# One GLU unit and the last token transposes ahead of the q units, and a mix stage on tokens scaled by their norm alone

**Trace summary.** How to read it: one execution, slowest core, us unless ns; L and a number is a source line. 1 busy time by engine, 2 the same in 40 slices (tenths; PEclk the granted TensorE clock), 3 DMA queues, 4 the chain that set the end, 5 groups by cost and what they waited for, 6 DMA issues and landing times. The chain is left out here.

```text
span 891.8 us, 7880 instructions; the slowest of 8 cores (870.2 to 891.8 us)
## 1 busy us (share of the span) xinstructions
PE 701.5 (79%) x2637; PEld 440.1 (49%) x2637; DVE 579.5 (65%) x1400; ACT 209.5 (23%) x404; POOL 213.6 (24%) x187
## 2 busy tenths in 40 slices
PE   6788969999999499979983887867676676666664
PEld 1267958888885388858762342424242322222221
DVE  1374448889893896388849767666666576655553
ACT  2365112112113210488632020202020201000001
POOL 0011220807051000000004433333333243323310
PEclk9999888889989689998897899999999999999997
DMA  8991755464557962388959999999999999999992
GB/s 259 346 296 62 263 195 200 162 214 157 187 202 214 298 228 89 128 297 256 341 196 260 333 341 347 331 335 339 341 334 336 344 338 338 339 337 342 340 327 108
DMA packets 38120, 238.47 MB, mean 267 GB/s; under 512 B 6304, under 2 KB 6720, under 8 KB 11584
## 3 DMA queue, kind: packets, MB, share of 16 engines
q0 software_dynamic: 19008, 134.23, 44.4%
q1 hardware_dynamic: 17872, 98.48, 33.2%
q10 hardware_dynamic: 1200, 5.26, 2.0%
HBM read 237.39 MB, written 0.56 MB: 267 GB/s over the span
## 5 line engine op out<-in xcount | busy, mean ns | idle before, releaser
L1771 PE MATMUL pr_acc<-pr_row,pr_diagonal 128*128 128x512 f32 x512 | 256.9, 630 | 127.4 <-DVE pr_diagonal L1708 120.9
L1557 POOL DMA_INDIRECT pr_row<-in_experts,pr_expert x124 | 131.1, 1057 | 431.0 <-PE pr_acc L1771 216.2
L1771 PEld LDWEIGHTS pr_acc<-pr_row,pr_diagonal 128*128 128x128 f32 x512 | 90.0, 194 | 290.4 <-DVE pr_diagonal L1708 214.8
L1698 DVE SCALAR_TENSOR_TENSOR pr_row<-pr_row,h 128x1024 f32<-128x1024 f32 x128 | 156.7, 1224 | 99.6 <-DMA pr_row<-in_experts,pr_expert 98.8
L1541 ACT ACTIVATE pr_acts<-pr_dots 128x1 f32<-128x1 f32 x128 | 25.9, 202 | 306.3 <-DVE pr_row L1698 306.3
L1708 DVE TENSOR_SCALAR pr_diagonal<-ident,pr_acts,pr_gates 128x128 f32<-128x128 f32 x128 | 49.7, 388 | 36.7 <-ACT pr_acts L1541 36.2
L348 DVE SCALAR_TENSOR_TENSOR conv<-padded,taps,conv 128x128 f32<-128x128 f32 x240 | 65.9, 351 | 0.0
L213 DVE TENSOR_TENSOR st_lo<-st_raw,st_hi 128x1024 fp32r<-128x1024 f32 x38 | 48.1, 1289 | 20.4 <-ACT st_hi L203 20.3
L203 ACT ACTIVATE st_hi<-st_raw 128x1024 fp32r<-128x1024 f32 x42 | 43.2, 1055 | 72.9 <-DMA st_raw<-in_w_k 40.5
L268 PE MATMUL at_k_bank<-h_hi,st_hi 128*128 128x512 f32 x128 | 54.5, 426 | 1.0 <-DVE st_lo L213 1.0
L269 PE MATMUL at_k_bank<-h_lo,st_hi 128*128 128x512 f32 x128 | 52.8, 413 | 0.0
(11 more groups left out here) (287 smaller groups left out, 998.8 us busy)
## 6 DMA issues: line engine op xcount, KB each, us to landing
st_raw<-in_w_mod_late SPq DMA_DIRECT2D x16, 1024.0 KB, 8.7
mod_space<-in_w_mod SPq DMA_DIRECT2D x8, 1024.0 KB, 18.6
st_raw<-in_w_glu SPq DMA_DIRECT2D x8, 1024.0 KB, 6.0
st_raw<-in_w_query SPq DMA_DIRECT2D x6, 1024.0 KB, 11.0
st_raw<-in_w_k SPq DMA_DIRECT2D x4, 1024.0 KB, 7.3
st_raw<-in_w_q SPq DMA_DIRECT2D x4, 1024.0 KB, 15.6
st_raw<-in_w_g SPq DMA_DIRECT2D x4, 1024.0 KB, 6.2
st_raw<-in_w_v SPq DMA_DIRECT2D x4, 1024.0 KB, 10.9
```

Of the source, the lines that this page charges most:

```text
L1557: nc.gpsimd.indirect_dma_start(rows[at % RING], None, a["experts"], bass.IndirectOffsetOnAxis(ap=expert[:, ORDER[at]:ORDER[at] + 1], axis= ...
L1698: v.scalar_tensor_tensor(out=u, in0=u, scalar=1.0, in1=h2[:], op0=ALU.mult, op1=ALU.mult, accum_out=dots[:, slot:slot + 1]).then_inc(dotte ...
L1771: nc.tensor.matmul(acc[half][:], diagonal[at % DIAGONALS][:], rows[at % RING][:, D + half * HALF:D + (half + 1) * HALF], start=(at == 0), ...
```

**Timings so far.**

- time, median of 3 runs: 895.91 us (893.66 to 895.95)
- time of the profiled execution: 893.66 us
- its span, slowest core (core 2): 891.8 us (all cores 870.2 to 891.8)
- TensorE busy: 701.5 us (79%)
- VectorE busy: 579.5 us (65%)
- ScalarE busy: 209.5 us (23%)
- GpSimd busy: 213.6 us (24%)
- DMA: 238.47 MB, mean 267 GB/s
- mean granted TensorE clock, core 2: 0.930

**Computes.**

```python
def _modulate(h, shift, scale):
    return h * (1.0 + scale) + shift
...
        hc = _modulate(_rms_norm(cx, gain[0]), csh1, csc1)
        st_f, st_b = _context_states(hc, w_in[layer], log_gamma)
        h = _modulate(_rms_norm(lat, gain[0]), sh1, sc1)
        y = _mixer(h, *mixer_w, rope, st_f, st_b)
        lat = lat + g1 * _rms_norm(y, gain[1])
        h = _modulate(_rms_norm(lat, gain[2]), sh2, sc2)
        lat = lat + g2 * _rms_norm(_peer(h, *peer_w), gain[3])
...
# _mixer
    proj = h @ w_in
    q, k, v, g_ret, glu_a, glu_b, gate_a, gate_b = jnp.split(proj, IN_SPLITS, axis=-1)
...
    y_f = _retention_scan(q, k, v, log_gamma[0], state_f)
    y_b = _retention_scan(jnp.flip(q, axis=2), jnp.flip(k, axis=2), jnp.flip(v, axis=2), log_gamma[1], state_b)
...
    u = glu_a * jax.nn.sigmoid(glu_b)
    u = _depthwise_conv(u, conv_w, conv_b)
...
    merged = jax.nn.sigmoid(gate_a) * branch_a + jax.nn.sigmoid(gate_b) * branch_b
    return merged @ w_out
```

**Modification.** In the head stage the order of the loads changes: one GLU unit ahead of the q units, the second GLU unit and the key unit of head 1 right behind them, and the four mod units of head 0 behind those. On TensorE the eight transposed groups of the last token tiles move from inside the context projection to behind it, four of them inside the first GLU unit. VectorE turns both key halves of head 0 and splits the key unit of head 1 before it sums the four mod units.

In the mix stage the tokens are no longer modulated. The split into high and low parts multiplies by the token's norm factor instead. The scale is applied to the products per channel, and the shift is added as shift times the column sums of the weights, which 20 matmuls with a matrix of ones make. As context and latent tokens have different scale and shift, the context tiles (unit x4) come first, are read out of all eight banks (`keep_context`), and the latent tiles follow in the same banks. The rows of scale and shift, their store and their broadcast loads go.

```diff
     def split_high(self, act, n):
         if not self.is_split(n):
             return
-        if self.kinds[n] != "tokens":
-            self.wait_loaded(act, n)
+        self.wait_loaded(act, n)
         for half in range(2):
             raw, hi, _ = self.places(n, half)
             m = 2 * self.nth(n) + half
+            if m >= self.HALVES:
+
+                act.wait_ge(self.used, m - self.HALVES + 1)
             if self.kinds[n] == "tokens":
-
-                act.wait_ge(self.modulated, self.modulated_before(n) + half + 1)
-            if m >= self.HALVES:
-
-                act.wait_ge(self.used, m - self.HALVES + 1)
-            self.nc.scalar.activation(hi, raw, ACT.Copy).then_inc(self.high, 1)
+                self.nc.scalar.activation(hi, raw, ACT.Copy, scale=self.scale_of(n, half)).then_inc(self.high, 1)
+            else:
+                self.nc.scalar.activation(hi, raw, ACT.Copy).then_inc(self.high, 1)
...
     def split_low(self, engine, eng, n, which):
 
...
         for half in halves:
             raw, hi, lo = self.places(n, half)
             eng.wait_ge(self.high, 2 * self.nth(n) + half + 1)
-            engine.tensor_tensor(lo, raw, f32(hi), ALU.subtract).then_inc(self.low[which], 1)
+            if self.kinds[n] == "tokens":
+                engine.scalar_tensor_tensor(out=lo, in0=raw, scalar=self.scale_of(n, half), in1=f32(hi), op0=ALU.mult,
+                                            op1=ALU.subtract).then_inc(self.low[which], 1)
+            else:
+                engine.tensor_tensor(lo, raw, f32(hi), ALU.subtract).then_inc(self.low[which], 1)
...
-    plan = [(("k", 0), a["w_k"][0], "both")] + [(("q", n), a["w_q"][n], "pe") for n in range(HEADS)]
-    for h in range(HEADS):
-        mods, glus = [("mod", 4 * h + n) for n in range(4)], [("glu", 2 * h + n) for n in range(2)]
-        if h:
-            plan += [(("k", h), a["w_k"][h], "both")]
-            order = mods[0:2] + glus[0:1] + mods[2:4] + glus[1:2]
-        else:
-            order = glus[0:1] + mods[0:2] + glus[1:2] + mods[2:4]
-        for name, n in order:
-            plan += [((name, n), a["w_mod_late" if name == "mod" else "w_glu"][n], "dve" if name == "mod" else "pe")]
+    sources = {"k": ("w_k", "both"), "q": ("w_q", "pe"), "glu": ("w_glu", "pe"), "mod": ("w_mod_late", "dve")}
+    order = [("k", 0), ("glu", 0)] + run_of("q", 0, HEADS - 1) + [("glu", 1), ("k", 1)] + run_of("mod", 0, 3)
+    for h in range(1, HEADS):
+        if h > 1:
+            order += [("k", h)]
+        order += run_of("mod", 4 * h, 4 * h + 1) + [("glu", 2 * h)] + run_of("mod", 4 * h + 2, 4 * h + 3) + [("glu", 2 * h + 1)]
+    plan = [((name, n), a[sources[name][0]][n], sources[name][1]) for name, n in order]
...
-MIX_ORDER = (run_of("g", 0, 3) + run_of("x", 0, 4) + run_of("v", 0, 3) + run_of("ga", 0, 3) + run_of("gb", 0, 3) + run_of("conv", 0, 3)
+MIX_ORDER = (run_of("g", 0, 3) + [("x", 4)] + run_of("x", 0, 3) + run_of("v", 0, 3) + run_of("ga", 0, 3) + run_of("gb", 0, 3) + run_of("conv", 0, 3)
              + run_of("ret", 0, 3) + [("out", n) for n in (0, 2, 1, 3)])
 
-WEIGHTS_DONE = ("x", 2)
+WEIGHTS_DONE = ("x", 0)
...
+            stream.load(sp, unit["glu", 0])
+            sp.dma_start(turn[:], a["turn"]).then_inc(turn_loaded, 16)
             stream.load(sp, unit["q", 0])
-            sp.dma_start(turn[:], a["turn"]).then_inc(turn_loaded, 16)
-            stream.load(sp, unit["q", 1])
...
-            for g in range(2 * KT, 3 * KT):
-                high_part(g)
...
                 if h:
                     load_distances(h)
                 else:
+                    for g in range(2 * KT, 3 * KT):
+                        high_part(g)
+                    gate_glu(0)
                     act.wait_ge(lg_ready, 1)
                 decays(h)
                 if h == 0:
...
                     s.activation(c_row[:], c_row[:], ACT.Silu).then_inc(c_row_ready, 1)
                     for b in range(2):
                         copy_q(b)
-                    store_mods()
-                gate_glu(2 * h)
+                else:
+                    gate_glu(2 * h)
                 if h + 1 < HEADS:
                     stream.split_high(act, unit["k", h + 1])
                 gate_glu(2 * h + 1)
...
                 if h == 0:
                     turn_keys(0, 0)
                     rotate_own()
+                    turn_keys(0, 1)
+                    stream.split_low(v, dve, unit["k", 1], 1)
                     dve.wait_ge(c_row_ready, 1)
-                    for n in range(2):
+                    for n in range(4):
                         sum_mod(n)
-                    turn_keys(0, 1)
-                    for n in range(2, 4):
-                        sum_mod(n)
-                    stream.split_low(v, dve, unit["k", 1], 1)
                     continue
...
-                        if h == 0 and k % 2:
-                            turn_group(2 * KT + (KT * j + k) // 2)
...
             def glu_unit(i):
 
                 pair = banks(i // 2, "glu", i % 2)
+                if i == 0:
+                    pe.wait_ge(own_ready, 1)
                 stream.wait_loaded(pe, unit["glu", i])
                 w = stream.whole(unit["glu", i], KT)
                 for part in range(2):
                     for k in range(KT):
                         mm = nc.tensor.matmul(pair[part][:, 0:WIN], w[:, k, part * P:(part + 1) * P], own[:, k, :], start=(k == 0), stop=(k == KT - 1))
+                        if i == 0 and k % 3 == 2:
+                            turn_group(2 * KT + S_BANKS + 2 * part + k // 3)
                 mm.then_inc(stream.pe_read, 1)
...
             latent_keys(0, 0)
             context_keys(0)
+            for g in range(2 * KT, 2 * KT + S_BANKS):
+                turn_group(g)
+            glu_unit(0)
+            turn_group(3 * KT - 1)
             for c in range(2 * HEADS):
                 query(c)
-            turn_mods()
             for h in range(HEADS):
                 if h:
                     context_keys(h)
                     scores(h - 1)
                     latent_keys(h, 0)
-                glu_unit(2 * h)
+                    glu_unit(2 * h)
                 latent_keys(h, 1)
...
+        weight_sums = [h2[:, side * HALF:(side + 1) * HALF] for side in range(2)]
+        ones_r = p.sb("mx_ones", [P, P], F32R)
...
-            for i in range(4):
-                sp.dma_start(rows[i], mod_rows[i // 2:i // 2 + 1, (1 - i % 2) * D:(2 - i % 2) * D].to_broadcast([P, D])).then_inc(rows_loaded, 16)
-                if i == 1:
-                    for n in (base + stream.RAWS, base + stream.RAWS + 1):
-                        stream.load(sp, n)
+            for n in (base + stream.RAWS, base + stream.RAWS + 1):
+                stream.load(sp, n)
...
-            def keep_z(k):
-
-                act.wait_ge(z_summed, k + 1)
-                s.activation(z_t[:, k, :], bank[k][:], ACT.Copy).then_inc(z_kept[0], 1)
+            def keep_sums():
+
+                for side in range(2):
+                    act.wait_ge(weights_summed, side + 1)
+                    s.activation(weight_sums[side], sum_bank[side][:], ACT.Copy).then_inc(sums_kept, 1)
+                act.wait_ge(sums_kept, 2)
+                for k in range(KT):
+                    s.activation(z_t[:, k, :], weight_sums[1], ACT.Copy, scale=shift_col(1, k)).then_inc(ctx_shifted, 1)
...
+                if (name, i) == ("x", 4):
+                    keep_sums()
...
-            def modulate(n):
-
-                if n > LAST or stream.kinds[n] != "tokens":
-                    return
-                pair = n - unit["x", 0]
-                context = int(2 * pair >= LT)
-                scale, shift = rows[2 * context], rows[2 * context + 1]
-                x = stream.whole(n, 2)
-                dve.wait_ge(rows_loaded, 64)
-                stream.wait_loaded(dve, n)
-                for half in range(2):
-                    v.tensor_tensor(x[:, half, :], x[:, half, :], scale, ALU.mult).then_inc(tok_scaled, 1)
-                for half in range(2):
-                    t = 2 * pair + half
-                    dve.wait_ge(tok_scaled, t + 1)
-                    v.scalar_tensor_tensor(out=x[:, half, :], in0=x[:, half, :], scalar=rstd[:, t:t + 1], in1=shift,
-                                           op0=ALU.mult, op1=ALU.add).then_inc(stream.modulated, 1)
+            def add_shift(k):
+
+                dve.wait_ge(ctx_shifted, k + 1)
+                v.scalar_tensor_tensor(out=z_t[:, k, :], in0=weight_sums[0], scalar=shift_col(0, k), in1=z_t[:, k, :], op0=ALU.mult,
+                                       op1=ALU.add).then_inc(shifted, 1)
+
+            def keep_context(k):
+
+                if k < KT - 1:
+                    dve.wait_ge(z_ctx_summed, k + 1)
+                else:
+                    stream.wait_used(dve, unit["x", 4])
+                dve.wait_ge(shifted, k + 1)
```

(112 more changed lines are left out.)

5 lines of the change are left out of this document (removed).

**Forecast.** The prediction took TensorE to bound both stages. Minus 4.3 us in the mix stage and plus 1.5 in the head stage made about 3 us saved: 893.0 us, range 886.5 to 899.

**After the run.** Change in run time: -0.43%.

The changed kernel takes 889.86 us (median of 26 executions) beside 893.62 us of the kernel before on the same chip: ratio 0.9957, 95% interval 0.9941 to 0.9973, or about 3.8 us less. In some executions, whatever the kernel, the cores of one die have a lower granted clock and the time is 1 to 5% longer; the ratios leave those executions out. The direction, the size (3 us forecast) and the mechanism in head 1 came as forecast; several terms had other sizes.

A forecast was written before the change was run, and what follows sets the result against it.

The forecast's parts named there:

- The 6.9 us wait for head 1's key unit goes, but its gain is given back in head 1: Head stage: loading the key unit earlier removes TensorE's 6.9 us wait; the gain of 9 us is lost again.
- A new wait of some 10 us at the second key half: Head 1: TensorE waits some 10 us for VectorE, held by the late third and fourth mod units.
- Head 1's context projection would end at 127 us: Head stage: this projection on TensorE ends near 127 us instead of 136.2.
- the removed stops in head 0's projection: Head stage: head 0's context projection no longer stops for the last tokens' scaling, about 2 us.
- Some 12 us from there to the end of the two sums, 20.7 us of VectorE's work behind it, keys turned at 160 us, a loss of 1 to 2 us: Head 1, after 127 us: late mod sums, then VectorE's chain to about 160 us, where TensorE began at 158 before.
- A new wait of 5.4 us between context and latent tokens: Mix stage: context sums are read out only behind the split of unit x1 and eight taps, about 5.4 us.
- The weight sums cost 4.8 us: Mix stage: 20 added matmuls of weight sums on TensorE at 0.24 us each, 4.8 us.
- 4.8 us net in the mix stage, less 1 if the clock falls again after the new wait: Mix stage: removed wait and slow matmuls against weight sums and read-out wait, 4.8 us saved, less 1 for the clock.
- 2.5 had been forecast: Mix stage: some 2.5 us of matmuls at the low clock behind the old 12.6 us wait go.
- All behind the mix stage shifts along: After the mix stage: everything later moves with the sum of about 3 us saved.

The follow-up runs named there:

- the mix part alone: The changed kernel with the old head order, so only the mix stage differs from the kernel before: ratio 0.9934 to it, 5.8 us less.
- the head part alone: The kernel before with the new order of loads, transposes, GLU unit and key turns, mix stage untouched: ratio 0.9976 to it, 2.1 us less.

**Why the prediction was right.**

The change made the kernel about 0.4% faster (0.9957, interval 0.9941 to 0.9973; 3.8 us), and its main cause is the mix stage: with the mix part alone, on a second chip, the kernel took 5.8 us less than before (3.6 to 8.0), and the stretch from the last scores to the first value matmul took 83.6 us, beside 88.6 with the head part alone. There TensorE's 12.6 us wait for the modulated tokens is gone, and less has come in its place: weight sums of 5.9 us and a new wait of 5.4. The head part bought nothing in the head stage (197.5 us with the new order, 197.1 with the old one), since head 2 cannot begin before VectorE has turned head 1's keys, and VectorE was not earlier: on the slowest cores head 2 began at 173.75 us with the old head order and at 173.62 with the new one, each time right behind VectorE's turn of the second keys. (In the kernel before itself TensorE was the last to be ready there on seven of eight cores, by 1.4 to 2.9 us, so the two are close.)

- *The 6.9 us wait for head 1's key unit goes, but its gain is given back in head 1.* Right, and shown. TensorE's context projection of head 1 ended 14.5 us earlier (121.7 against 136.2 us on core 2), but VectorE idled 7.3 us for two mod units, the first of which got its slot only then, and its taps began at 134.78 us, as before (134.97). Leaving those two mod units out brought the taps to 119.8 us, head 2 forward by 9.2 us and the end of the head stage by 6.7.
- *A new wait of some 10 us at the second key half.* The wait came in two parts, 2.9 us for a GLU unit, which the prediction didn't have, and 6.5 us for the keys. The second key half began 3.2 us earlier all the same, but the granted clock behind the wait was 0.60 (154.6 to 160 us), where the same matmuls had 1.00 before, so head 2 began only 0.9 us earlier and the head stage ended 0.5 us earlier. VectorE had turned the first keys 1.9 us earlier and the second ones 0.5 us later than before, as its 20 taps between them took 9.1 us beside GpSimd's work and not 5.9.
- *Head 1's context projection would end at 127 us.* Mis-sized: it ended at 121.7. The prediction gave the removed stops in head 0's projection 2 us. But from the first matmul of that projection to the first query matmul it took 16.8 us before and 17.0 after, though the first GLU unit, 4.6 us where it stood alone, now lies in between. And head 1's projection itself took 7.7 us and not 9.7, at a granted clock of 0.92 and not 0.74.
- *Some 12 us from there to the end of the two sums, 20.7 us of VectorE's work behind it, keys turned at 160 us, a loss of 1 to 2 us.* The lengths held: 12.6 us to 134.3, and 20.2 us from there to 154.5. The prediction had taken the load into a freed slot at 6.9 us from a wait of TensorE; from the end of the projection to the first of the two late sums it was 6.5. As the lengths start from 121.7 and not 127, the loss didn't come: the head part alone was 0.5 to 3.7 us faster in its time, with no gain in the head stage of its trace. Where those 2.1 us lie stays open, and so does whether they add to the mix part's gain.
- *A new wait of 5.4 us between context and latent tokens.* Right: 5.41 us. With VectorE's read-out of the context sums moved ahead of the next unit's low part and eight tap operations the wait was gone.
- *The weight sums cost 4.8 us.* 5.9 us in the changed kernel on core 2, 5.1 on the second chip.
- *4.8 us net in the mix stage, less 1 if the clock falls again after the new wait.* The clock did fall, to 0.54 of full speed over the 7 us behind the wait, matmuls 0.43 us apart and not 0.23 (its two levels, 1.2 and 2.4 GHz), and it cost more than 1: without the wait the token products took 55.3 us and not 63.1, 7.8 us less, so about 2.4 us are the clock's. That the net was 5.0 us on the second chip and 4.3 on the first (90.7 to 86.4) all the same is partly luck, since what was saved was larger than forecast too. On the second chip, with the head part alone, the old wait was 13.6 us and not 12.6 (median of the cores), and the token products behind it took 58.4 us, 3.1 more than the 55.3 without any wait, where 2.5 had been forecast.
- *All behind the mix stage shifts along.* The first query matmul of the retrieval came 3.3 us earlier on core 2, after 3.2 at the values. The retrieval itself took 427.6 us beside 426.8 (medians over the cores). On the second chip it took 428.8 us with the mix part alone and 426.4 with the head part alone, so there part of the 5.0 us does not reach the time; why is not shown.

The Trainium skill, "TensorE: Matmul & The Clock Gate", Part 1, says that a gate on TensorE's clock lets half or all of the pulses through by how busy the engine has been; the trace agrees, since both long waits in the mix stage, 12.6 us before and 5.4 us after, are followed by matmuls at 0.43 us.

**What to carry to other kernels.**

When a wait of the busiest engine is taken away, look at which other engine has an unbroken chain up to the next meeting point, and at everything that its start waits for. Here VectorE's chain began at 134.97 us before, held by the late key unit, and at 134.78 after: the key unit no longer held it, but two mod units did that the new order had made late, and so little of what TensorE gained could pass. A load order is also an order of slots: a unit put behind one that is read late is late itself, even if nobody seems to wait for it. And a short wait costs the slow matmuls behind it too: moving eight read-outs ahead of work that was not urgent shortened the mix stage by 7.8 us for a wait of 5.4.

**What the runs showed of the hardware.**

VectorE's tap operations (128x128, fp32, both inputs in SBUF) can stretch while GpSimd works. 24 of them took 6.39 us with GpSimd idle, 0.27 each; 20 took 8.08, 9.13 and 13.28 us in three kernels, 0.40 to 0.66 each, beside 3.4, 4.7 and 10.0 us of GpSimd's work. But the delay can fall on GpSimd instead. On core 2 of the kernel before, the taps hardly stretched and GpSimd's operation took 5.18 us:

```profile
165.55 5.94 DVE L348 SCALAR_TENSOR_TENSOR conv<-padded,taps,conv 128x128 f32<-128x128 f32 x20
...
168.54 5.18 POOL L213 TENSOR_TENSOR st_lo<-st_raw,st_hi 128x1024 fp32r<-128x1024 f32 x1 [1.93 <-ACT st_hi L203]
```

On core 3 of the kernel with the mix part alone GpSimd's took 2.40 us and the taps stretched:

```profile
162.99 8.08 DVE L352 SCALAR_TENSOR_TENSOR conv<-padded,taps,conv 128x128 f32<-128x128 f32 x20
...
165.36 2.40 POOL L217 TENSOR_TENSOR st_lo<-st_raw,st_hi 128x1024 fp32r<-128x1024 f32 x1 [1.31 <-ACT st_hi L203]
```

Which of the two is delayed differs between the cores of one kernel: with the mix part alone the 20 taps took 5.9 us on two cores and 8.1 to 10.6 on six. What decides it, no run here shows. When 26 tap operations were moved into VectorE's idle time, later taps fell under GpSimd's work and took 4.7 us more, but the sums of the mod units, which had been there before, took 3.4 us less: some 1.3 us in all (medians of the cores). The Trainium skill, "GPSIMD Engine Reference", section 1 (Specifications), says that GpSimd shares its SBUF interfaces with VectorE, with contention for VectorE instructions that have two SBUF inputs; the traces agree, also with the sums of the mod units (128x1024), which took 2.3 us under GpSimd's work and 1.22 without it.
